# The tail of a streaming encoder step: sample tile as token halves on 128 partitions, gate weights in 16 KB runs

### What does this kernel compute?

```python
x = x + _moe(_rmsnorm(x, g_ffn), ...)               # each token: 4 weighted expert rows
x = x + (p_i @ w_ple_proj) * jax.nn.sigmoid(_rmsnorm(x, g_ple) @ w_ple_gate)
y_prompt = _rmsnorm(xp, g_final)
y_sample = _rmsnorm(xs, g_final)
```

### What was edited?

The sample tile is kept as two column halves on partitions 0 to 63 and 64 to 127, so that its elementwise work has 128 partitions and 512 columns; row sums of its squares are folded by a small matmul. The gate weights are loaded by blocks of input rows, 16 KB per partition, instead of by column halves in 2 KB runs, with transposes that take every eighth column. The norm's factor of the sample tile moves from its rows to the sigmoid's scale. The wait for the final factors moves down to the first `close`. The squares and the close of tile 1 are split into column halves, the latter over VectorE and ScalarE, with two stores.

```diff
-            def rows_back(t):
-                r = ROWS[t]
-                src = yscr[...].rearrange("(p k h) n -> p k (h n)", k=TOPK, h=2)
-                    sp.dma_start(Yg[t][0:r, k, :], src[:, k, :]).then_inc(yg[t][k], 16)
+                    if t < 2:
+                        sp.dma_start(Yg[t][:, k, :], src.rearrange("(p k h) n -> p k (h n)", k=TOPK, h=2)[:, k, :]).then_inc(yg[t][k], 16)
+                    else:
+                        sp.dma_start(paired_rows[:, k, :],
+                                     src.rearrange("(p k h) n -> h p k n", k=TOPK, h=2)[:, :, k, :]).then_inc(yg[t][k], 16)
-            w_gate_rows = A["w_ple_gate"][0].rearrange("(c p) n -> p c n", p=P)
+            w_gate_rows = A["w_ple_gate"][0].rearrange("(p c) n -> p c n", p=P)
-            for h in range(2):
-                sp.dma_start(wple[:, :, h * GW:(h + 1) * GW], w_gate_rows[:, :, h * GW:(h + 1) * GW]).then_inc(wple_in[h], 16)
-                rows_back(TAIL[h + 1])
+            for part in range(2):
+                cs = slice(part * QC, (part + 1) * QC)
+                sp.dma_start(wple[:, cs, :], w_gate_rows[:, cs, :]).then_inc(wple_in[part], 16)
+                rows_back(TAIL[part + 1])
...
+            sp.wait_ge(rows_ok, 2 * NT + 3)
+            sp.dma_start(O["y_prompt"][0, P:2 * P, GW:D], H[:, 1, GW:D]).then_inc(y_out, 16)
+            sp.wait_ge(final_ok, 1)
+            sp.dma_start(O["y_prompt"][0, P:2 * P, 0:GW], H[:, 1, 0:GW]).then_inc(y_out, 16)
...
             evac_tile(0)
             tail_squares(2, 0)
             tail_squares(2, 2)
+            evac_tile(2)
+            tail_squares(2, 1)
             sigmoid(0, 0)
-            evac_tile(2)
             sigmoid(0, 1)
-            tail_squares(2, 1)
             evac_tile(1)
             tail_squares(3, 0)
             sigmoid(2, 0)
-            sigmoid(2, 1)
             tail_squares(3, 2)
             sigmoid(1, 0)
+            half_squares(0)
             sigmoid(1, 1)
-            tail_squares(3, 1)
+            half_squares(1)
+            act_e.wait_ge(rstd_ok, 4 * NT)
+            act_e.wait_ge(rows_ok, 2 * NT + 2)
+            s.activation(H[:, 1, 0:GW], H[:, 1, 0:GW], ACT.Copy, scale=ss[:, 3, 1:2]).then_inc(final_ok, 1)
...
             def tile_to_T(t):
-                rows = X[0:r, t, :] if t < 2 else rows2[0:r, :]
+                pe.wait_ge(x2_ok, TAIL.index(t) + 1)
                 for c in range(DC):
-                    last = T.transpose(ps[...], rows[:, c * P:(c + 1) * P], ident[0:r, 0:r])
+                    if t < 2:
+                        last = T.transpose(ps[:, 4 + c // 4, (c % 4) * P:(c % 4 + 1) * P], X[:, t, c::DC], ident[:, :])
+                    else:
+                        for h in range(2):
+                            hh = slice(h * DEC, (h + 1) * DEC)
+                            last = mm(ps[hh, 4, c * DEC:(c + 1) * DEC], X[hh, 2, c:GW:DC], ident[hh, hh], True, True)
...
+            def gate_part(t, h, part):
+                for c in range(part * QC, (part + 1) * QC):
+                    last = mm(ps[:, gate_bank(t) + h, :], tailT[:, c, COL[t]:COL[t] + P], wple[:, c, h * GW:(h + 1) * GW], c == 0, c == DC - 1)
+            def fold_squares(k):
+                pe.wait_ge(sumsq, NT * k + 2)
+                mm(ps[:, 7, k:k + 1], fold[:, :], ss[:, k, 2:3], True, True).then_inc(fold_ps, 1)
             tile_to_T(0)
             pe.wait_ge(hT_sb, 2 * DC + 1)
             pe.wait_ge(wple_in[0], 16)
-            gate_half(0, 0)
+            gate_part(0, 0, 0)
+            gate_part(0, 1, 0)
             tile_to_T(2)
+            fold_squares(2)
+            pe.wait_ge(dT_ok, 1)
             pe.wait_ge(wple_in[1], 16)
-            gate_half(0, 1)
+            gate_part(0, 0, 1)
+            gate_part(0, 1, 1)
...
             combine(2).then_inc(x2_ok, 1)
-            V.tensor_scalar(rows2[0:DEC, :], X[0:DEC, 2, :], ss[0:DEC, 2, 2:3], None, ALU.mult).then_inc(rows_ok, 1)
-            dve.wait_ge(tail_in[3], 16)
-            tlink(side_gate(0, 0))
             combine(1).then_inc(x2_ok, 1)
+            sample_mean(2)
+            side_gate(0, 0)
             side_gate(0, 1).then_inc(x3_ok, 1)
...
+            dve.wait_ge(tail_in[3], 48)
             close(0)
+            side_gate(1, 0).then_inc(half_ok, 1)
...
+            side_gate(1, 1).then_inc(half_ok, 1)
+            tlink(V.tensor_tensor(H[:, 1, GW:D], X[:, 1, GW:D], gfin[:, GW:D], ALU.mult))
+            V.tensor_scalar(H[:, 1, GW:D], H[:, 1, GW:D], ss[:, 3, 1:2], None, ALU.mult).then_inc(rows_ok, 1)
```

More of the change, by code:

```diff
@@ L195, in build @@
         ones = sb("ones", [P, P])
-        grow = sb("grow", [24, P])
-        gT = sb("gT", [P, 24])
+        grow = sb("grow", [16, P])
+        gT = sb("gT", [P, 16])
+        gP = sb("gP", [P, DC])
+        fold = sb("fold", [P, P])
+        sq_half = sb("sq_half", [P, 2])
         wff = sb("wff", [P, DC, FH])
@@ L243, in build @@
         tailT = ring[:, 0, 0:DC * NTOK].rearrange("p (c n) -> p c n", c=DC)
-        ple_low = ring[0:DEC, 0, DC * NTOK:DC * NTOK + GW]
         pickT = tok_rows[:, 0:NTOK]
@@ L247, in build @@
         tsig = ring[:, 7, D:2 * D]
-        rows2 = ring[:, 7, 2 * D:3 * D]
+        gfin_pair = ring[:, 7, 2 * D:2 * D + GW]
+        paired_rows = ring[:, 6, 0:TOPK * GW].rearrange("p (k n) -> p k n", k=TOPK)
         Yg = [ring[:, 4 + t, :].rearrange("p (k n) -> p k n", n=D) for t in range(NT)]
@@ L289, in build @@
         pickw_ok, pickT_ps, pickT_sb, ret_ps = sem("pickw_ok"), sem("pickT_ps"), sem("pickT_sb"), sem("ret_ps")
-        low_ok, dT_ok = sem("low_ok"), sem("dT_ok")
+        paired_ok, dT_ok = sem("paired_ok"), sem("dT_ok")
+        fold_ps, mean_ok, half_ok, final_ok = [sem(n) for n in ("fold_ps", "mean_ok", "half_ok", "final_ok")]
         y_sb, rowi_ok, y_dma, yrow_free = sem("y_sb"), sem("rowi_ok"), sem("y_dma"), sem("yrow_free")
@@ L379, in side_result @@
             return ple_pair if h is None else hflat[:, t * D + h * GW:t * D + (h + 1) * GW]
[L381 to L385, removed]
         SIDE_BANKS = (5, 4)
@@ L494, in rows_back @@
             def rows_back(t):
-                r = ROWS[t]
-                src = yscr[2 * t * P * TOPK:2 * (t * P + r) * TOPK, :].rearrange("(p k h) n -> p k (h n)", k=TOPK, h=2)
+                src = yscr[2 * t * P * TOPK:2 * (t * P + ROWS[t]) * TOPK, :]
                 sp.wait_ge(piece_used, nl * PPI + (t + 1))
                 for k in range(TOPK):
-                    sp.dma_start(Yg[t][0:r, k, :], src[:, k, :]).then_inc(yg[t][k], 16)
-            w_gate_rows = A["w_ple_gate"][0].rearrange("(c p) n -> p c n", p=P)
+                    if t < 2:
[3 more added lines that the diff above has]
+                                     src.rearrange("(p k h) n -> h p k n", k=TOPK, h=2)[:, :, k, :]).then_inc(yg[t][k], 16)
@@ L507, in _ @@
             sp.wait_ge(piece_used, nl * PPI + 4)
             sp.dma_start(gfin, A["g_final"].rearrange("(a n) -> a n", a=1).to_broadcast([P, D])).then_inc(tail_in[3], 16)
[L510 to L514, removed]
+            for h in range(2):
+                sp.dma_start(down(gfin_pair, h), A["g_final"][h * GW:(h + 1) * GW].rearrange("(a n) -> a n", a=1).to_broadcast([DEC, GW])).then_inc(tail_in[3], 16)
@@ new lines, in _ @@
+            sp.wait_ge(rows_ok, 2 * NT + 1)
+            sp.dma_start(O["y_prompt"][0, 0:P, :], H[:, 0, :]).then_inc(y_out, 16)
+            sp.wait_ge(rows_ok, 2 * NT + 2)
+            for h in range(2):
+                sp.dma_start(O["y_sample"][0, :, h * GW:(h + 1) * GW], down(H[:, 2, 0:GW], h)).then_inc(y_out, 16)
+            sp.wait_ge(rows_ok, 2 * NT + 3)
+            sp.dma_start(O["y_prompt"][0, P:2 * P, GW:D], H[:, 1, GW:D]).then_inc(y_out, 16)
+            sp.wait_ge(final_ok, 1)
+            sp.dma_start(O["y_prompt"][0, P:2 * P, 0:GW], H[:, 1, 0:GW]).then_inc(y_out, 16)
@@ L517, in _ @@
+            sp.wait_ge(y_out, 16 * 5)
         @block.gpsimd
@@ L622, in _, with sample_power @@
                 pool.sem_inc(yrow_free, 1)
-            for k in (2, 3):
-                for t in TAIL:
-                    norm_power(k, t)
+            def sample_power(k):
+                pool.wait_ge(mean_ok, k - 1)
+                g.tensor_tensor(ss[:, k, 2:3], ss[:, k, 2:3], half[:, 0:1], ALU.pow).then_inc(rstd_ok, 1)
+            norm_power(2, 0)
+            sample_power(2)
+            norm_power(2, 1)
+            norm_power(3, 0)
+            sample_power(3)
+            pool.wait_ge(sumsq, 4 * NT + 1)
+            pool.wait_ge(half_ok, 3)
+            link(g.tensor_scalar(ss[:, 3, 1:2], sq_half[:, 1:2], 1.0 / D, sq_half[:, 0:1], ALU.mult, ALU.add))
+            g.tensor_tensor(ss[:, 3, 1:2], ss[:, 3, 1:2], half[:, 0:1], ALU.pow).then_inc(rstd_ok, 1)
         @block.scalar
@@ L637, in link @@
                 act_e.wait_ge(act_seq, n)
-            for i, nm in enumerate(("g_mix", "g_ffn", "g_ple")):
+            for i, nm in enumerate(("g_mix", "g_ffn")):
```

(118 more changed lines are left out.)

### Where does the old version spend its time?

How to read it: one execution, slowest core, us unless ns; L and a number is a source line. 1 busy time by engine, 2 the same in 40 slices (tenths; PEclk the granted TensorE clock), 3 DMA queues, 4 the chain that set the end, 5 groups by cost and what they waited for, 6 DMA issues and landing times.

```text
span 1275.4 us, 15417 instructions
## 1 busy us (share of the span) xinstructions
PE 1190.8 (93%) x5921; PEld 498.5 (39%) x5921; DVE 315.9 (25%) x890; ACT 179.9 (14%) x416; POOL 75.0 (6%) x143
## 2 busy tenths in 40 slices
PE   6999988999999999999998898999999989988876
PEld 5565665443333333333333333333333323333332
DVE  2343555252121121211111111111211111111154
ACT  3232442020010001000010000010100000000022
POOL 6000012000000000000000000000000000000000
PEclk8999976999999999999999999999999999999989
DMA  9970147639999999999999999999999999999981
GB/s 285 337 227 17 54 171 268 279 142 417 426 430 427 428 426 385 429 426 428 430 427 428 427 429 428 429 420 428 427 428 428 428 429 427 428 428 427 422 245 41
DMA packets 67510, 459.29 MB, mean 360 GB/s; under 512 B 9076, under 2 KB 26076, under 8 KB 42884
## 3 DMA queue, kind: packets, MB, share of 16 engines
q1 hardware_dynamic: 61344, 447.51, 85.6%
q0 software_dynamic: 4048, 10.70, 2.3%
q10 hardware_dynamic: 2068, 0.37, 0.2%
HBM read 444.16 MB, written 19.45 MB: 363 GB/s over the span
## 4 chain that ended last, share of the span: by engine, by line
PE 70%; DMA 25%; ACT 2%; DVE 1%; SPq 1%; issue 0%; POOLq 0%; POOL 0%; ACTq 0%; DVEq 0%
PE ps L877 66%; DMA ring<-in_w_up 15%; DMA ring<-in_w_gate 8%; PE ps L1170 1%; DMA ring<-in_g_final 1%; ACT area L781 1%; PE ps L889 1%; SPq L499 1%; DMA ring<-in_cache_fox_k 1%; DVE X L1812 0%; PE ps L991 0%; PE ps L993 0%; PE ps L1022 0%; PE ps L898 0%; ACT ring L698 0%
## 5 line engine op out<-in xcount | busy, mean ns | idle before, releaser
L877 PE MATMUL ps<-ring,area 128*64 128x512 f32 x3264 | 725.9, 595 | 43.0 <-DMA ring<-in_w_up 31.6
L877 PEld LDWEIGHTS ps<-ring,area 128*64 128x64 f32 x3264 | 228.7, 137 | 491.1 <-issue 410.6
L1653 DVE TENSOR_SCALAR area<-ps 128x512 f32<-128x512 f32 x32 | 22.1, 692 | 356.3 <-PE ps L877 356.3
L877 PE MATMUL ps<-H,area 128*64 128x512 f32 (+1 forms) x408 | 98.5, 600 | 0.0
L877 PE MATMUL ps<-area 128*64 128x1 f32 (+9 forms) x780 | 91.2, 303 | 2.3 <-DVE area L1645 1.0
L618 POOL DMA_INDIRECT expert_rows<-area,rowi x33 | 32.1, 974 | 893.6 <-ACT area L786 893.6
L1659 DVE TENSOR_SCALAR area<-ps 128x512 f32<-128x512 f32 x34 | 23.5, 692 | 222.1 <-PE ps L877 213.1
L877 PE MATMUL ps<-ring 128*64 128x64 f32 (+7 forms) x288 | 65.3, 406 | 11.8 <-ACT ring L700 6.8
L877 PE MATMUL ps<-hT,ring 128*128 128x320 f32 x256 | 74.4, 446 | 0.0
L877 PE MATMUL ps<-ring,hT 128*128 128x512 f32 (+2 forms) x224 | 73.3, 548 | 0.5 <-ACT hT L744 0.5
L877 PEld LDWEIGHTS ps<-area 128*64 128x64 f32 (+4 forms) x780 | 41.9, 136 | 70.0 <-issue 67.2
(11 more groups left out here) (230 smaller groups left out, 544.3 us busy)
## 6 DMA issues: line engine op xcount, KB each, us to landing
ring<-in_w_gate SPq DMA_DIRECT2D x64, 2048.0 KB, 25.4
ring<-in_w_up SPq DMA_DIRECT2D x64, 2048.0 KB, 25.5
ring<-in_w_down SPq DMA_DIRECT2D x64, 2048.0 KB, 26.6
ring<-in_w_in SPq DMA_DIRECT2D x16, 512.0 KB, 8.5
expert_rows<-ring SPq DMA_DIRECT2D x1, 5120.0 KB, 17.8
ring<-in_w_in SPq DMA_DIRECT2D x2, 2048.0 KB, 9.9
ring<-in_w_o SPq DMA_DIRECT2D x2, 2048.0 KB, 14.9
ring<-expert_rows SPq DMA_DIRECT2D x8, 512.0 KB, 16.5
```

The lines of the kernel that those rows point to most:

```text
L877: return T.matmul(out, lhsT, rhs, start=first, stop=last)
L1653: V.tensor_scalar(gate, ps[:, b, :], LIMIT, None, ALU.min).then_inc(g_sb, 1)
```

### What were the times without the change?

| | us |
|---|---|
| median of 3 runs | 1277.12 (1275.39 to 1284.55) |
| span of the profiled execution | 1275.4 (its own time is not listed apart; the lowest run took 1275.39) |
| TensorE busy | 1190.8 (93%) |
| VectorE busy | 315.9 (25%) |
| ScalarE busy | 179.9 (14%) |
| GpSimd busy | 75.0 (6%) |

### What did the forecast say?

One chain bounds the last 60 us: gate products on TensorE, then tile 1's serial close. 3.7 + 1.4 + 2.9 + 1.2 - 0.8 = 8.4 us saved, taking 1277.1 to about 1268.5, range 1263.5 to 1273.5.

### Faster or slower?

The edit cost 0.76% of the run time.

The change made the kernel slower: 1287.3 us median of 7 runs against 1277.24 us of the kernel before beside it. The ratio is 1.0076, with a 95% interval of 1.005 to 1.0103. The slowest run of the kernel before took 1284.89 us and the fastest of the changed one 1285.59.

The account below looks back on a forecast made before the run.

Parts of the forecast that it names:

- All transfers land some ten microseconds earlier, thanks to 16 KB runs and 128 partitions: Tail from 1214 us: the 6.9 MB still open, with 16 KB runs and 128 partitions, would land ten microseconds earlier.
- 16 KB runs help: Gate weights' loads: their 2 KB runs were one reason given for 233 and 283 GB/s, against 414 before.
- 64 partitions slow the sample rows down: Sample rows' reads: going to 64 partitions only was the other reason given for 233 and 283 GB/s, against 414.
- The gate products start at about 1220.5, and part of the clock's loss goes: Gate products start once tile 0 is evacuated: 3.7 us saved, and perhaps 1.4 of 2.8 lost to the clock.
- TensorE's two later waits, 2.9 us, go: TensorE's waits of 2.34 us before tile 1's transposes and about 0.6 at the sample tile both go: 2.9 us.
- The new transposes cost 0.8 us: On TensorE, the sample tile's 16 small transposes and the strided reads add about 0.8 us.
- The close saves 1.2 us: At the end, the 1024-column square and the 1.29 us close are halved, less a second store's issue: 1.2 us.
- The way to the other side: About 1279 us if strided transposes and ScalarE's new order stall TensorE beyond the transfers' gain, gate weights still coming last.

### Why was the prediction wrong?

The prediction expected 1268.5 us, faster by 8.4; measured were 1287.3 us, slower by ten. **Main cause: the new read of the sample rows uses only two of the 16 transfer engines.** Its source is ordered with the two column halves outermost, and from 1218 to 1224 us the 16 engines had a mean busy share of 0.15 and moved 56 GB/s, against 1.05 and 193 GB/s before; from 1222 to 1228 us the share was 0.13, which is 2.1 engines. Issuing each read as two, with 64 tokens outermost, took the kernel to 1274.72 us (ratio 0.9974 to the kernel before). Cutting the old kernel's reads of the sample rows into 62 and 2 tokens, with nothing else changed, brought the same share and 55 GB/s and made it slower, to 1292.52 us.

The Trainium skill, DMA: Bandwidth & Descriptors (Why a DMA increments its semaphore by 16 and not by 1), says that the number of engines is the largest up to 16 that divides the sizes of the slowest dimension of both sides, leaving out dimensions of size 1. By that rule 2 and 62 get two engines and 64 and 128 all sixteen; the traces agree, with shares of 0.15 for the 2 halves, 0.15 for 62 tokens, 1.06 for 64 and 1.00 for 128.

The steps of the prediction, one by one:

- **All transfers land some ten microseconds earlier, thanks to 16 KB runs and 128 partitions.** This is the step that failed. The prediction looked at packet length and partitions, and neither at the order of the dimensions nor at how many engines the new read would use. The four sample reads ended 5 to 7 us apart, the last at about 1241, where the kernel before had them summed at 1231.5. TensorE's transposes of the sample tile began at 1241.82 instead of 1234.38.
- **16 KB runs help.** No gain could be seen: with each sample read issued as two, gate weights in 2 KB runs gave 1274.87 us and in 16 KB runs 1274.72. In the kernel before, the transfers under way from 1230 to 1236 us, weights in 2 KB runs among them, moved 399 GB/s. Beside a sample read to 128 partitions the two lengths were not compared.
- **64 partitions slow the sample rows down.** This held. With two reads to 64 partitions each the transfers moved 226 GB/s from 1218 to 1224 us, with all engines busy; with one read to 128 partitions, of the same packets, 413. With that read, in plain memory order so that the sample tokens got other rows, the kernel took 1270.99 us (ratio 0.9952). The spacing of the rows in device memory, which that read changed too, does not explain it: the rows of prompt tile 1 are spaced as the sample rows are and go to 128 partitions, and by the order of the queue they were part of what moved at 399 GB/s in the kernel before. The Trainium skill, SBUF — State Buffer (Door 1: The DMA port swizzle; "Can I just issue two DMAs to hit both halves?"), has 64 partitions reach 8 of 16 ports, for at most about 218 GB/s, and lets two transfers, one to each half of the partitions, add up to little more than one. The traces are in line with both: 193 GB/s and then, from 1222 to 1228 us, 156 with reads to one half, and 219 and 226 with reads to both, in stretches where other transfers moved beside them.
- **The gate products start at about 1220.5, and part of the clock's loss goes.** They did: 1220.08, with 7.13 us for the first 16 records instead of 9.66. But here the number came right by luck, as it came from the flaw: while the sample rows crawl on two engines, the first weights land early. The old kernel with 62 and 2 tokens showed the same early start (1219.76) with its weights in 2 KB runs, and with the reads by halves the wait (4.73 us) and the slow clock (9.71 us) were back. Without the flaw it took the read to 128 partitions (start at 1221.00, 7.13 us).
- **TensorE's two later waits, 2.9 us, go.** The 2.34 us before tile 1's transposes went. But the wait at the sample tile, 0.56 us before, grew to 14.60 us; 1.84 us for the second gate weights came on top, and the 32 gate records behind it took 12.26 us instead of 10.72, as the clock had fallen to 0.50 (1.2 GHz) in the idle time and was still at 0.56 from 1246.3 to 1250. With each sample read issued as two, both of the old waits were gone.
- **The new transposes cost 0.8 us.** They cost more: the sample tile's take 2.19 us instead of 0.71, and the fold of its squares comes on top. The strided ones of the other tiles are nearly free, 1.16 us for eight against 1.09.
- **The close saves 1.2 us.** From TensorE's end to the last store's issue it went from 5.60 to 4.94 us, so 0.66.
- **The way to the other side.** The prediction put a slower kernel, about 1279 us, down to strided transposes and a new order of ScalarE's work that stall TensorE. The kernel did come out slower, but by another way: none of the long waits of TensorE ended with ScalarE (its longest for ScalarE is 1.29 us), and the new transposes took 1.48 us more for the sample tile and 0.07 for each of the others.

The account on TensorE: the sample transposes begin 7.44 us late (1241.82 against 1234.38); they and the squares' fold take longer and the second weights come late, so that the next products begin 11.26 us late (1246.36 against 1235.10); the slow clock makes that 12.8 at their end; the wait before tile 1's transposes, 2.34 us, is gone, and the last products with the fold take 0.2 us longer, which leaves 10.7 at TensorE's end; the close gives back 0.66. That is the ten microseconds measured.

With all engines and all partitions the sum of the forecast was about right: TensorE ended at 1259.92 us instead of 1266.78, and with the close that makes 7.5 us in the spans, where 8.4 were forecast. Its terms were less so, and that they nearly made up for each other is luck: the gate products started 3.2 us earlier (3.7 forecast), the clock gave back 2.5 (1.4), the two later waits 2.9 (2.9) and the close 0.66 (1.2), while the sample tile's transposes and folds cost 1.6 and the last products 0.2 more (0.8 in all). The forecast itself has a slip of 0.2 us: 8.4 from 1277.1 leaves 1268.7, not 1268.5.

### What carries over to other kernels?

Before a transfer's pattern is changed, write out the outermost dimension of both sides: here sizes of 64 and 128 kept all engines busy, and 2 and 62 left 14 of 16 idle, so prefer one that 16 divides and beware of a `rearrange` that puts a factor of two in front. In a trace, read the transfers' busy share beside their rate while transfers are under way: here a low rate at a low share meant few engines (51 GB/s at 0.13), and a low rate at a full share meant engines that need longer for each packet (226 GB/s at 1.06, with 64 partitions). When several transfers share a queue, a gain at its head may be paid by a later one, so follow all of them to their landing.

### What did the runs show of the hardware?

- While reads with 62 and 2 rows outermost were under way, the transfers ran at a share of 0.15 and 55 GB/s; with 2 halves of 64 rows outermost at 0.15 and 56 GB/s, and for six microseconds at 0.13 and 51 GB/s. With 64 rows on 64 partitions the rate was 156 to 226 GB/s at a full share, with 128 rows on 128 partitions 413 GB/s.
- The time of an engine for 2 KB, worked out from share and rate, was some 83 ns with 2 halves outermost, 80 ns with 128 rows on 128 partitions and 154 ns with 64 rows on 64 partitions: the first lost its rate by too few engines, the last by engines that need twice as long.
- Runs of 2 KB and of 16 KB for 4 MB of weights gave the same time, 1274.87 and 1274.72 us, beside sample reads to 64 partitions.
- A slow transfer on two engines also held the issue of what came after it: SyncE needed 25.45 us to issue four reads of 256 KB, against 13.99 before and 8.32 with 128 rows on 128 partitions.
- Reading every eighth column for a transpose cost 0.07 us for eight blocks of 128 by 128.
